# Second block of a two-block transformer: four loads begun later, matmuls ordered by halves, a square root and copies moved

**Profiler page.** The page is one execution under the profiler, slowest core; times in us unless marked ns, Lnnn a source line. Parts: engine busy times, 40 slices in busy tenths (PEclk is TensorE's granted clock), DMA queues, the critical chain, the costliest instruction groups (busy, mean ns, idle before and its releaser), DMA issues.

```text
span 1502.5 us, 16692 instructions
## 1 busy us (share of the span) xinstructions
PE 1336.0 (89%) x6945; PEld 753.2 (50%) x6945; DVE 469.7 (31%) x745; ACT 396.3 (26%) x634; POOL 60.7 (4%) x118
## 2 busy tenths in 40 slices
PE   6978799899989988988898889888887998799998
PEld 6867433343333333332333333333223897699986
DVE  4486411101101111010111110111103676677765
ACT  4646210211111011010110010001003665655553
POOL 4000100000000000000000000000001410000000
PEclk9979897999999999999999999999999998899999
DMA  9325396999999999999999999999999863355530
GB/s 338 141 91 182 112 350 272 419 415 417 418 417 416 416 418 417 417 416 418 417 417 416 418 418 417 416 417 418 418 416 372 242 209 108 112 174 171 194 113 28
DMA packets 121884, 480.82 MB, mean 320 GB/s; under 512 B 8464, under 2 KB 43435, under 8 KB 89040
## 3 DMA queue, kind: packets, MB, share of 16 engines
q1 hardware_dynamic: 119344, 474.78, 80.0%
q0 software_dynamic: 2464, 4.95, 1.6%
HBM read 478.38 MB, written 1.31 MB: 319 GB/s over the span
## 4 chain that ended last, share of the span: by engine, by line
PE 55%; DMA 30%; DVE 6%; ACT 6%; issue 2%; SPq 0%; DVEq 0%; ACTq 0%
DMA ring<-in_w_dn_dram 23%; PE ps L1765 21%; PE ps L2034 12%; PE ps L2073 8%; DMA arena<-in_w_dn_dram 7%; PE ps L2006 4%; PE ps L2087 2%; ACT arena L843 2%; PE ps L2014 1%; DVE W L1116 1%; PE ps L2045 1%; ACT W L694 1%; PE ps L2059 1%; PE ps L2053 1%; PE ps L2198 1%
## 5 line engine op out<-in xcount | busy, mean ns | idle before, releaser
L2034 PE MATMUL ps<-ring,arena 128*64 128x512 f32 x1472 | 334.0, 603 | 7.1 <-DMA ring<-in_w_gu_dram 7.0
L2034 PEld LDWEIGHTS ps<-ring,arena 128*64 128x64 f32 x1472 | 102.8, 138 | 221.7 <-issue 195.6
L2073 PE MATMUL ps<-ring,arena 128*64 128x512 f32 x760 | 179.9, 604 | 33.2 <-DMA ring<-in_w_dn_dram 32.8
L1765 PE MATMUL ps<-W,X 128*128 128x512 f32 (+2 forms) x804 | 188.1, 397 | 20.7 <-DVE W L1116 14.6
L1765 PE MATMUL ps<-X,W 128*128 128x256 f32 x1632 | 200.2, 286 | 3.7 <-DVE X L1709 1.6
L1765 PEld LDWEIGHTS ps<-X,W 128*128 128x128 f32 x1632 | 199.1, 194 | 5.0 <-issue 2.3
L1116 DVE TENSOR_TENSOR W<-ring,W 128x2048 fp32r<-128x2048 f32 (+3 forms) x67 | 151.8, 2266 | 101.6 <-ACT W L694 101.6
L1398 DVE TENSOR_SCALAR arena<-ps 128x512 f32<-128x512 f32 x32 | 22.1, 691 | 513.2 <-PE ps L2034 513.2
L1765 PEld LDWEIGHTS ps<-W,X 128*128 128x128 f32 x804 | 155.9, 200 | 51.2 <-DVE W L1116 15.6
L694 ACT ACTIVATE W<-ring 128x2048 fp32r<-128x2048 f32 (+3 forms) x67 | 126.1, 1882 | 108.8 <-PE ps L1765 107.1
L856 ACT ACTIVATE arena<-arena 128x512 f32<-128x512 f32 x32 | 20.1, 630 | 464.4 <-DVE arena L1398 464.4
(11 more groups left out here) (330 smaller groups left out, 922.7 us busy)
## 6 DMA issues: line engine op xcount, KB each, us to landing
ring<-in_w_gu_dram SPq DMA_DIRECT2D x184, 1024.0 KB, 20.1
ring<-in_w_dn_dram SPq DMA_DIRECT2D x95, 1024.0 KB, 24.2
arena<-in_w_gu_dram SPq DMA_DIRECT2D x72, 1024.0 KB, 19.5
arena<-in_w_dn_dram SPq DMA_DIRECT2D x33, 1024.0 KB, 24.5
ring<-in_w_up_dram SPq DMA_DIRECT2D x22, 1024.0 KB, 5.0
ring<-in_w_in_dram SPq DMA_DIRECT2D x16, 1024.0 KB, 12.6
ring<-in_w_down_dram SPq DMA_DIRECT2D x11, 1024.0 KB, 4.8
ring<-in_w_o_dram SPq DMA_DIRECT2D x4, 1024.0 KB, 5.0
```

Source lines behind the costliest of these rows:

```text
L1765: y = e.matmul(o, l, r, start=start and i == 0, stop=stop and i == 2)
L2034: y = e.matmul(ps[c * 64:c * 64 + 64, use[0], :], xs[:, k, c0:c0 + CAP], w[:, half * D + c * 512:half * D + (c + 1) * 512], start=False, s ...
L2073: y = e.matmul(ps[c * 64:c * 64 + 64, DB, :], a, w[:, kk % 2, c * 512:(c + 1) * 512], start=kk == 0, stop=kk == KD - 1)
```

**Old kernel.**

| what | value |
|---|---|
| median of 3 runs | 1504.65 us (1501.92 to 1504.82) |
| profiled execution, its time | 1504.26 us |
| profiled execution, its span | 1502.5 us |
| TensorE matmul busy | 1336.0 us (89%) |
| VectorE busy | 469.7 us (31%) |
| ScalarE busy | 396.3 us (26%) |
| GpSimd busy | 60.7 us (4%) |
| mean granted TensorE clock | 0.966 of full |

**Computes.**

```python
def second_block(x, ...):
    h = rms_norm(x, g_pre_mix[l])
    proj = h @ w_in[l]
    q, k, v, xr, gr = split(proj)
    attn = moba_attention(heads(q), heads(k), heads(v), rel_bias)   # softmax(q k * scale + bias) v, 8 heads of 64
    xr = causal_dwconv(xr, w_conv_lru[l], b_conv_lru[l])
    lru = rg_lru(xr, w_r[l], b_r[l], w_i[l], b_i[l], lam[l]) * gelu(gr)
    mix = concatenate([attn, lru]) @ w_out[l]
    x = x + rms_norm(mix, g_post_mix[l])
    h = rms_norm(x, g_pre_ffn[l])
    up = causal_dwconv(h @ w_up[l], w_conv_ffn[l], b_conv_ffn[l])
    c_u, c_g = split(up)
    ffn = (gelu(c_g) * c_u) @ w_down[l]
    return x + rms_norm(ffn, g_post_ffn[l])

def rg_lru(x, ...):
    r, i = sigmoid(x @ w_r + b_r), sigmoid(x @ w_i + b_i)     # block-diagonal
    log_a = -8 * r * softplus(-lam)
    u = sqrt(-expm1(2 * log_a)) * (i * x)
    return scan(h[t] = exp(log_a)[t] * h[t-1] + u[t])
```

**Patch.** GpSimd begins its load of `g_final` after the down projection of expert 30 instead of after the up projection of expert 31, and its four loads of `w_r` and `w_i` after its first two products with `g_final`. In slot 16, in the second half of slot 20 and in slot 34 TensorE runs all hi-by-hi matmuls first, then those with the weights' lo, then those with the activations' lo, and each group waits only for what it reads. The square root of the recurrence moves from behind the exponentials to between them, split 30 goes between the last eight, and the scan goes ahead of split 30. VectorE copies all six banks of turned attention weights (ScalarE took three). The lower half of slot 34 is computed by GpSimd. The transposes of the attention output go ahead of the matmuls of slot 31. The last matmuls of slot 33 and of the down projection run bank by bank.

```diff
@@ gpsimd
-            e.wait_ge(*BK.filled(U_up[NE - 1][1]))
+            e.wait_ge(*BK.filled(U_dn[NE - 2]))
             e.dma_start(gfin, bc(I["g_final"]...)).then_inc(s_gfin, 16)
             e.memset(ar(3072, 1024), 0.0).then_inc(pool.sem, 1)
-            e.wait_ge(*pool["wz", 0])
-            for i, n in enumerate(("w_r_2", "w_i_2")):
-                ...
             e.wait_ge(s_gfin, 16)
             for n in range(2):
                 for t in range(2):
                     e.wait_ge(*hsum["ple", 2 * n + t])
                     e.tensor_tensor(u[:, t, c], h[:, t, c], gfin[:, c], ALU.mult).then_inc(s_y, 1)
+                if n == 0:
+                    e.wait_ge(*pool["wz", 0])
+                    for i, name in enumerate(("w_r_2", "w_i_2")):
+                        ...
+            hi, lo = halved(34)
+            e.wait_ge(s_hi, 35)
+            e.tensor_tensor(lo, loads[SPL[34]][0], hi.bitcast(F32), ALU.subtract).then_inc(s_lo34, 1)
@@ scalar
-            split(29)
-            for c in range(8, 16):
-                exps(c)
             e.wait_ge(s_var, 1)
             e.activation(tv, tv, ACT.Sqrt).then_inc(s_root2, 1)
+            split(29)
+            for c in range(8, 12):
+                exps(c)
             split(30)
+            for c in range(12, 16):
+                exps(c)
+            for t in range(2):
+                e.wait_ge(*BK.filled(U_v2[t]))
+                e.activation(v2[:, t, :], whole(U_v2[t]), ACT.Copy, scale=rs[:, t:t + 1])...
             ...
             e.activation(gr, gr, ACT.Gelu_apprx_tanh).then_inc(s_gelu, 1)
-            (the copies of v2)
-            for g in (1, 3, 5):
-                e.wait_ge(*BK.filled(U_w2[g]))
-                e.activation(PT3[:, g * 512:(g + 1) * 512], whole(U_w2[g]), ACT.Copy)...
@@ vector
+            e.wait_ge(*lru["av2", 0])
+            e.scalar_tensor_tensor(out=tv, in0=rg, scalar=1.0, in1=tv, ...).then_inc(s_var, 1)
             split(28)
             ...
             split(29)
-            (the same scalar_tensor_tensor)
+            (the four scans, which stood behind the reciprocal)
             gelu_in(0)
             gelu_in(1)
             split(30)
+            for g, x in enumerate(U_w2):
+                e.wait_ge(*BK.filled(x))
+                e.tensor_copy(PT3[:, g * 512:(g + 1) * 512], whole(x)).then_inc(taken[x[0]], 1)
             e.wait_ge(exps2, 16)
             step(e.reciprocal(rsum, rsum))
             ...
-            for g in (0, 2, 4):
-                (copies, behind the product of scan and gelu)
             ...
             split(33)
-            split(34)
@@ tensor
+            def rows_first(s, ks, uses, x_hi_ready, x_ready, part_free):
+                hi, lo = halved(s)
+                e.wait_ge(s_hi, s + 1)
+                for part, (z, w) in enumerate(((xin[0], hi), (xin[0], lo), (xin[1], hi))):
+                    if part == 1:
+                        e.wait_ge(*lo_done(s))
+                    for i, k in enumerate(ks):
+                        if part == 0:
+                            e.wait_ge(*x_hi_ready(k))
+                        if part == 2:
+                            e.wait_ge(*x_ready(k))
+                        for t in range(2):
+                            ...
+                            y = e.matmul(whole(uses[t]), z[:, k, t * P:(t + 1) * P], w[:, i, :], ...)
+            (columns_first: the same for matmuls whose stationary operand is the weight)
-            rows_in(16, range(0, 4), 0, pg0, xin, 0, 7, 512, 512, hT_ready).then_inc(s_pair, 1)
+            rows_first(16, range(0, 4), [U_pg[t][0] for t in range(2)], lambda k: x_hi["ple", k // 2], hT_ready, s_pair)
-            for m in range(2):
-                columns_in(20, m, whole(U_xr[m], T), range(4, 8), yT_ready)...
+            columns_first(20, U_xr[0:2], range(4, 8), lambda k: [x_hi["fin2", k // 2 - 2]], yT_ready)
             rows_in(30, (4, 5), 0, U_mix, xin, 4, 3, 512, 1024, mix_ready).then_inc(s_pair, 1)
-            rows_in(31, (6, 7), 0, U_mix, xin, 4, 3, 512, 1024, mix_ready).then_inc(s_pair, 1)
             (the transposes of the attention output)
+            rows_in(31, (6, 7), 0, U_mix, xin, 4, 3, 512, 1024, mix_ready).then_inc(s_pair, 1)
             for i in range(22):
-                e.wait_ge(s_lo, 35 + i)
+                if i == 0:
+                    columns_first(34, U_cv[0:2], range(KD), fT_hi_ready, fT_ready)
+                    continue
+                e.wait_ge(*lo_done(34 + i))
```

More of the change, by code:

```diff
@@ L357, in build_program @@
         x_hi = Events(sem("s_x_hi"), attn=4, c=3, sb=2, mla=2, ple=4, fin=2, fin2=2, lru=4, aT=2, ffn=4)
-        s_hi, s_lo, s_pair = sem("s_w_hi"), sem("s_w_lo"), sem("s_w_pair")
+        s_hi, s_lo, s_lo34, s_pair = sem("s_w_hi"), sem("s_w_lo"), sem("s_w_lo34"), sem("s_w_pair")
         angle = Events(sem("s_angle"), sin=1, cos=1)
@@ L512, in unloaded, with lo_done @@
             if n in order:
-                return s_lo, order[n] + 1
+                return lo_done(order[n])
             return BK.filled(U_pp[1][1]) if n == L_pp else used_at[n]
+        def lo_done(s):
+            if s == 34:
+                return s_lo34, 1
+            return s_lo, s + (s < 34)
         def halved(s):
@@ L646, in _ @@
                               bc(Eoh[:, :, x:x + 1], [P, 2, CAP])).then_inc(s_Ex, 1)
-            e.wait_ge(*BK.filled(U_up[NE - 1][1]))
+            e.wait_ge(*BK.filled(U_dn[NE - 2]))
             e.dma_start(gfin, bc(I["g_final"].rearrange("(a d) -> a d", a=1), [P, D])).then_inc(s_gfin, 16)
             e.memset(ar(3072, 1024), 0.0).then_inc(pool.sem, 1)
-            e.wait_ge(*pool["wz", 0])
-            for i, n in enumerate(("w_r_2", "w_i_2")):
-                v = I[n][0].rearrange("(j s) c d -> s c j d", s=2)
-                for s2 in range(2):
-                    e.dma_start(wbd[i][64 * s2:64 * s2 + 64, :, 64 * s2:64 * s2 + 64], v[s2]).then_inc(s_wbd, 16)
             e.wait_ge(s_gfin, 16)
@@ L660, in _ @@
                     e.tensor_tensor(u[:, t, c], h[:, t, c], gfin[:, c], ALU.mult).then_inc(s_y, 1)
+                if n == 0:
+                    e.wait_ge(*pool["wz", 0])
+                    for i, name in enumerate(("w_r_2", "w_i_2")):
+                        v = I[name][0].rearrange("(j s) c d -> s c j d", s=2)
+                        for s2 in range(2):
+                            e.dma_start(wbd[i][64 * s2:64 * s2 + 64, :, 64 * s2:64 * s2 + 64], v[s2]).then_inc(s_wbd, 16)
             e.wait_ge(s_skew, 16)
@@ L1002, in _ @@
                 exps(c)
-            split(29)
-            for c in range(8, 16):
-                exps(c)
             e.wait_ge(s_var, 1)
             e.activation(tv, tv, ACT.Sqrt).then_inc(s_root2, 1)
+            split(29)
+            for c in range(8, 12):
+                exps(c)
             split(30)
+            for c in range(12, 16):
+                exps(c)
+            for t in range(2):
+                e.wait_ge(*BK.filled(U_v2[t]))
+                e.activation(v2[:, t, :], whole(U_v2[t]), ACT.Copy, scale=rs[:, t:t + 1]).then_inc(taken[U_v2[t][0]], 1)
             for x in U_gg:
@@ L1011, in _ @@
             e.activation(gr, gr, ACT.Gelu_apprx_tanh).then_inc(s_gelu, 1)
-            for t in range(2):
-                e.wait_ge(*BK.filled(U_v2[t]))
-                e.activation(v2[:, t, :], whole(U_v2[t]), ACT.Copy, scale=rs[:, t:t + 1]).then_inc(taken[U_v2[t][0]], 1)
-            for g in (1, 3, 5):
-                e.wait_ge(*BK.filled(U_w2[g]))
-                e.activation(PT3[:, g * 512:(g + 1) * 512], whole(U_w2[g]), ACT.Copy).then_inc(taken[U_w2[g][0]], 1)
             for c in range(4):
@@ L1607, in _ @@
                                            op1=ALU.add).then_inc(taken[x[0]], 1)
+            e.wait_ge(*lru["av2", 0])
+            e.scalar_tensor_tensor(out=tv, in0=rg, scalar=1.0, in1=tv, op0=ALU.add, op1=ALU.mult).then_inc(s_var, 1)
             split(28)
@@ L1614, in _ @@
             split(29)
-            e.wait_ge(*lru["av2", 0])
-            e.scalar_tensor_tensor(out=tv, in0=rg, scalar=1.0, in1=tv, op0=ALU.add, op1=ALU.mult).then_inc(s_var, 1)
             def gelu_in(i):
@@ L1622, in gelu_in @@
                 y.then_inc(taken[U_gg[i][0]], 1)
[L1624 to L1628, removed]
             for c in range(4):
@@ L1632, in _ @@
                 step(e.tensor_tensor_scan(xr[:, c, :], av[:, c, :], ig[:, c, :], 0.0, ALU.mult, ALU.add))
-            e.wait_ge(*own.now())
+            lru_done = own.now()
+            gelu_in(0)
+            gelu_in(1)
+            split(30)
+            for g, x in enumerate(U_w2):
+                e.wait_ge(*BK.filled(x))
+                e.tensor_copy(PT3[:, g * 512:(g + 1) * 512], whole(x)).then_inc(taken[x[0]], 1)
+            e.wait_ge(exps2, 16)
+            step(e.reciprocal(rsum, rsum))
+            sums2_done = own.now()
+            e.wait_ge(*lru_done)
             e.wait_ge(s_gelu, 1)
@@ L1636, in _ @@
```

(68 more changed lines are left out.)

**Forecast.** TensorE was taken to set the end, in a chain with VectorE's and ScalarE's splits and copies. Gains of 4.5 + 1.9 + 2 + 9.5 + 2, about 20 us, less 2.5 us, gave 1487 us, between 1480 and 1496.

**Outcome.** The edit saved 1.1% of the run time.

| what | before | after |
|---|---|---|
| median | 1503.45 us (4 runs, 1501.92 to 1504.82) | 1486.93 us (4 runs, 1486.03 to 1487.53) |
| profiled execution, its time and span | 1504.26 us, 1502.5 us | 1487.53 us, 1485.8 us |
| TensorE matmul busy | 1336.0 us | 1325.2 us |
| mean granted clock | 0.966 | 0.976 |

The ratio is 0.989, with a 95% interval of 0.9873 to 0.9907: 16.5 us faster. The 10.8 us by which TensorE's busy time shrank, with the same 6945 matmuls, is the sign that much of the gain is speed of matmuls and not only idle time.

What follows compares the result with a forecast made beforehand.

Steps and rivals of the forecast that it cites:

- the wait ahead of the feed-forward: TensorE's 5.5 us wait before the feed-forward shrinks by 1 us, with slot 34's lower half off VectorE and slot 33 bank by bank.
- the order of copies on VectorE: Attention: first copy of turned weights directly behind split 30 saves 4 us; full clock behind it 5 us, slot 30 1 us; less 0.5.
- The later loads: Last expert loads, late by 4.3 us: beginning GpSimd's loads later gives 3.5 us, plus 1 us of clock.
- The clock share of the term: At the last expert loads: another 1 us from a clock that no longer falls there.
- Upper halves first: Slot 16's 1.9 us wait for a lower half goes; about 1 us saved in slot 20, 1 us of 1.6 in slot 34.
- The output projection: Behind the attention: earlier transposes of the attention output save 1 us.
- The 2.5 us taken off for waits that move: Whole kernel: 2.5 us deducted from the summed gains for waits that move rather than vanish.
- the strongest argument for a slower kernel: Square root between exponentials: two more table loads on ScalarE, TensorE idles 4 us twice, 1508 us; chance of slower 0.02.

**Why the total was right, and three of its terms were not.**

The forecast was 1487 us and the kernel took 1486.93 us. The agreement is closer than the terms behind it: the loads and slot 16 were taken too large, and the wait ahead of the feed-forward had the wrong sign. That it is as close as 0.1 us is luck. The forecast counted 17.5 us down from a median of 1504.65 us; with a fourth run that median is 1503.45 us, and the gain is 16.5 us.

**The main cause: the order of copies on VectorE (forecast 9.5 us, found 9.8 us).** The step was that the first copy of turned weights, put directly behind split 30, is there in time, which saves the wait and keeps the clock up behind it. It held. Before the change VectorE ran scans and products ahead of the copies of turned attention weights, so that TensorE stood idle for 4.30 us, and behind that gap its clock was granted at 0.50. In the changed kernel the products of weights and values start 4.47 us sooner, measured from the transposes on, and take 5.28 us instead of 10.23 us. Together with 1.2 us for slots 30 and 31 that is 10.6 us, and 9.8 us of the 16.5 us net of 0.8 us lost in slots 28 and 29. Moving only the three copies that VectorE already had, and nothing else, gained 9.2 us by medians and 9.9 us within the trace up to the feed-forward. Putting the whole attention part back in the changed kernel cost 11.3 us by medians, and 12.7 us when each kernel is set against its own runs of before. The other edits of that part, which are the earlier square root, the earlier scans and ScalarE's copies handed to VectorE, gave nothing beyond that which the traces show: 9.8 us with them, 9.9 us without.

**About half of that is the clock.** The forecast read it from two rows: the products behind the gap took 228 ns each, the transposes ahead of it 116 ns. The test was to fill the gap with 30 transposes that compute nothing of use. The copy came no sooner, yet the products took 5.35 us instead of 10.23 us and the time fell by 5.5 us. So a wait of 4.3 us cost about 10 us. The Trainium skill says in "TensorE: Matmul & The Clock Gate", section "Part 1: The HAM clock gate": "the default state is throttled, and activity releases the throttle". The trace agrees as to the fall behind the gap, a granted clock of 0.50 from 1260 to 1265 us. On the way up the measurement says more: TensorE was busy throughout from 1260 to 1270 us, and the clock was still granted at 0.50.

**The later loads (forecast 4.5 us, found 2.7 us): mis-sized.** The step was "with those begun later I expect 3.5 us back, and another 1 us from a clock that no longer falls there". Up to the scatter of expert 30 it came: 4.37 us. But DMA was busy throughout up to the end of the stage (397 GB/s from 1110 to 1150 us before, 408 GB/s after), and the weights of expert 31 were still to land. TensorE then waited 0.32 us and 0.93 us for these, where it had not waited before, and 1.70 us was given back by the last scatter. With the loads begun early again the changed kernel was 2.2 us later from slot 16 on, and 2.6 us slower by medians. The clock share of the term is not shown: with the early loads the long wait came back (2.64 us), but the eight matmuls behind it took 1.94 us and not 3.22 us as in the kernel before. What was overlooked is that TensorE, once sooner, meets the next load.

**Upper halves first (forecast 1.9 us in slot 16, 1 us in slot 20, 1 us in slot 34; found about 0.9, 0.9 and 1.2 us).** None of the three was tried alone, but they can be read from several traces: three kernels have the old order there (the kernel before, that with three copies moved, that with the filled gap) and five the new one. The wait of 1.9 us ahead of slot 16 vanished, but slot 16 starts only 1.24 us sooner, because the 16 transposes ahead of it took 3.29 us instead of 2.26 us, with a mean granted clock of 0.67 from 1152 to 1157 us. From the last scatter to the transposes behind slot 18 the old order took 24.4, 24.4 and 23.2 us, the new one 22.6 to 23.3 us. The means are 24.0 and 23.1 us, but the ranges overlap: single pairs of traces show anything from nothing to 1.8 us. So the term of 1.9 us was taken too large, and the 0.9 us found in its place are an average with the clock in it. From the transposes ahead of the second half of slot 20 to its matmuls it is 2.5 us with the old order and 1.6 us with the new one, in every trace. Slot 34 begins about 6.05 us behind the start of its transposes with the old order and 4.9 us with the new one, again in every trace.

**The output projection (forecast 1 us, found 1.3 us).** Slots 30 to 33 took 22.94 us instead of 25.42 us. Of these 2.48 us, 1.2 us are the clock already counted above; the rest is the wait of 1.07 us that the earlier transposes of the attention output took away, and a remainder of 0.2 us.

**The wait ahead of the feed-forward (forecast 1 us shorter, found 1.7 us longer): wrong.** The step was that with the lower half of slot 34 off VectorE and slot 33 bank by bank, the wait of 5.5 us shrinks by 1 us. It grew to 7.18 us. GpSimd's subtraction ran from 1275.83 us for 4.59 us. Beside it an addition of one element per partition on VectorE, which normally takes 0.15 us, took 3.16 us and ended with it. Begun later, the subtraction let the addition take 0.16 us, and the wait was 4.19 us. With the subtraction on VectorE the wait was 5.50 us. So handing it to GpSimd is worth 1.3 us of waiting if it runs beside nothing that it blocks, and cost 1.7 us of waiting where the change put it. In the medians of the three kernels (1485.0, 1485.8 and 1486.9 us) neither is told from zero. The Trainium skill has the rule in "SBUF — State Buffer", section "Who interferes with whom": a VectorE instruction with two SBUF inputs contends with a GpSimd instruction that reads SBUF. It calls the port pair that the two share an exclusive lock, and says that issue order decides who blocks. The trace agrees: the addition, begun 1.45 us after the subtraction, was the one held. So does the addition's neighbour: a VectorE product with one input in PSUM took its usual 0.69 us beside it.

**The 2.5 us taken off for waits that move.** The terms added up to 19.9 us, and from the down projection of expert 30 to the end the traces differ by 16.9 us, so 3.0 us would have been right. What was given back is more than that: 1.70 us ahead of the last scatter, 1.69 us ahead of the feed-forward and 0.8 us in slots 28 and 29, 4.2 us in all. Part of it is made up by matmuls that ran at a better clock in the second half of slot 20 (0.5 us) and in slot 34 (0.9 us), for which the forecast had no term. That the sum came out near is in this respect luck.

The 0.8 us belong to the attention part: with it put back, slots 28 and 29 took 10.9 us again, as before, where the changed kernel takes 11.75 us. The square root's product, on GpSimd, held up a scaling by VectorE (1.74 us where it took 0.17 us before), and the lower half of slot 29 came 0.41 us late. With the attention part put back that product runs 6.7 us behind the scaling, which then takes 0.17 us. The table loads themselves, the strongest argument for a slower kernel (ScalarE makes one more of 1.28 us than before), cost TensorE no wait that the profile shows.

What stays open is the part behind the feed-forward's first transposes. Slot 34's first 48 matmuls took 6.3, 7.7 and 8.1 us, start to start, in three kernels (the changed one, that with early loads and that with the attention part put back) that all had waited 7.18 us ahead of them, so up to 2 us of any single trace are the clock's and not the kernel's.

**What to carry to other kernels.**

Price a gap on TensorE by the gap and by what the matmuls behind it took against the same form at full clock; here 4.3 us cost 10 us. To tell the two apart, fill the gap with matmuls of no use: if the time falls, the clock was the cost. In a list that runs in order, put first what TensorE waits for, and before handing work to GpSimd look at which VectorE instructions run beside it, however short they are: here an addition with two inputs in SBUF and a scaling with one were held. Before crediting a stretch to an edit, look at it in the trace of a kernel whose edit leaves it alone: here slots 16 to 18 differed by 1.1 us between two such kernels.

**What the hardware showed that was not expected.**

The lower clock outlasts the gap by far, and not equally long. Behind a wait of 4.3 us in the kernel before, the clock was 0.50 for 10 us and more while TensorE was busy throughout with small matmuls:

```profile
1265.00:1270.00 5.00, 5.00 (x25) 5.00 (x25) 0.00 (x0) 0.00 (x0) 0.00 (x0) 0.50 0.00 0
```

With the attention part put back in the changed kernel, the first 24 matmuls of slot 30 still took 7.98 us instead of 5.70 us:

```profile
1254.00:1259.00 5.00, 5.00 (x27) 5.00 (x27) 3.07 (x7) 1.49 (x1) 0.00 (x0) 0.57 0.00 0
1259.00:1264.00 5.00, 5.00 (x24) 5.00 (x24) 0.15 (x1) 0.00 (x0) 0.00 (x0) 0.50 0.00 0
1264.00:1272.00 8.00, 8.00 (x30) 6.35 (x30) 2.74 (x2) 0.41 (x1) 0.00 (x0) 0.73 0.41 133
```

A longer wait can leave a better clock behind it: in the changed kernel, with 7.18 us of waiting, slot 34 ran at 1.00 (first row), and with 5.50 us, the subtraction being on VectorE, at 0.66 (second row, that kernel). The length of the wait does not decide it: behind the same 7.18 us the two kernels with early loads and with the attention part put back took 7.7 and 8.1 us for the 48 matmuls that took 6.3 us in the changed one.

```profile
1291.00:1297.00 6.00, 5.45 (x43) 5.28 (x44) 4.51 (x10) 4.62 (x9) 0.00 (x0) 1.00 0.01 3
```

```profile
1289.00:1295.00 6.00, 6.00 (x36) 5.96 (x36) 3.54 (x6) 3.37 (x4) 0.00 (x0) 0.66 0.10 18
```

GpSimd's hold on VectorE also took in a scaling of eight elements per partition with one input in SBUF. In the changed kernel both end at the same time, 1240.5 us; in the kernel with the attention part put back, where GpSimd's product comes later, the scaling takes 0.17 us. The changed kernel:

```profile
1238.13 2.41 POOL L683 TENSOR_TENSOR arena<-arena,u 128x1024 f32<-128x1024 f32 x1 [7.83 <-ACT u L1013]
1238.83 1.74 DVE L1623 TENSOR_SCALAR sm<-sm 128x8 f32<-128x8 f32 x1
```
